# Gates and output products of two query groups, placed between the score sets of the attention

**Profiler page.** How to read it: one execution, slowest core, us unless ns; L and a number is a source line. 1 busy time by engine, 2 the same in 40 slices (tenths; PEclk the granted TensorE clock), 3 DMA queues, 4 the chain that set the end, 5 groups by cost and what they waited for, 6 DMA issues and landing times.

```text
span 1129.8 us, 20230 instructions; the slowest of 8 cores (1125.9 to 1129.8 us)
## 1 busy us (share of the span) xinstructions
PE 1046.7 (93%) x6869; PEld 509.7 (45%) x6869; DVE 494.6 (44%) x765; ACT 514.7 (46%) x608; POOL 233.2 (21%) x379
## 2 busy tenths in 40 slices
PE   1499999899999999999999999999999999999993
PEld 0244444555555554444444444444444444444441
DVE  5438867455322223454733443115544734333114
ACT  2467674999999995324611111113223611111112
POOL 1117410000011112214311111342113411111331
PEclk9999999999999999999999999999999999999997
DMA  8996130000055447994675554458993575554416
GB/s 158 186 173 156 42 61 10 2 1 2 11 76 77 64 73 112 176 197 64 84 101 76 76 77 64 68 82 129 193 209 58 75 103 77 78 77 64 68 31 149
DMA packets 69328, 101.16 MB, mean 90 GB/s; under 512 B 20976, under 2 KB 28656, under 8 KB 69232
## 3 DMA queue, kind: packets, MB, share of 16 engines
q0 software_dynamic: 41024, 68.99, 42.3%
q1 hardware_dynamic: 23168, 29.05, 11.0%
q10 hardware_dynamic: 5040, 1.84, 0.8%
HBM read 153.21 MB, written 8.39 MB: 143 GB/s over the span
## 4 chain that ended last, share of the span: by engine, by line
PE 84%; ACT 9%; DMA 4%; issue 2%; DVE 0%; SPq 0%; POOL 0%; POOLq 0%; ACTq 0%; DVEq 0%
PE psb L1143 25%; PE psb L899 21%; PE psb L1156 13%; PE psb L1030 7%; PE psb L966 5%; DMA KV<-w_ada_c 3%; ACT U L1258 3%; PE psb L1010 3%; PE psb L1054 3%; ACT xha L1258 3%; ACT sqa L1258 2%; PE psb L1083 2%; PE psb L931 1%; DMA U<-x_t 1%; PE psb L904 1%
## 5 line engine op out<-in xcount | busy, mean ns | idle before, releaser
L1030 PE MATMUL psb<-U,KV 128*128 128x512 bf16 x512 | 138.0, 377 | 20.4 <-ACT sqa L1258 6.6
L1143 PE MATMUL psb<-U,KV 128*128 128x512 bf16 x640 | 139.4, 379 | 0.0
L1188 ACT ACTIVATE tt<-psb 128x512 f32<-128x512 f32 x93 | 55.1, 596 | 183.4 <-PE psb L1143 116.8
L1562 DVE SCALAR_TENSOR_TENSOR U<-psb,small,U 128x512 f32<-128x512 f32 x64 | 48.0, 750 | 148.7 <-PE psb L1156 124.6
L1143 PEld LDWEIGHTS psb<-U,KV 128*128 128x128 bf16 x640 | 62.6, 98 | 75.5
L1143 PE MATMUL psb<-U,wr 128*128 128x512 bf16 x432 | 94.5, 379 | 0.0
L1258 ACT ACTIVATE U<-psb 128x1536 bf16<-128x1536 f32 x57 | 84.4, 1480 | 2.8 <-PE psb L1054 2.5
L1258 ACT ACTIVATE xha<-psb 128x1536 bf16<-128x1536 f32 x57 | 84.4, 1480 | 2.3 <-PE psb L1054 1.9
L1258 ACT ACTIVATE sqa<-psb 128x1536 bf16<-128x1536 f32 (+1 forms) x57 | 84.0, 1474 | 1.2 <-PE psb L1054 1.1
L1188 ACT ACTIVATE wq<-psb 128x512 f32<-128x512 f32 x50 | 29.6, 597 | 113.0 <-PE psb L1143 74.3
L1300 ACT ACTIVATE U<-U 128x512 bf16<-128x512 f32 x32 | 20.1, 629 | 130.5 <-DVE U L1562 130.5
(11 more groups left out here) (206 smaller groups left out, 1581.7 us busy)
## 6 DMA issues: line engine op xcount, KB each, us to landing
KV<-w_gu_c POOLq DMA_DIRECT2D x44, 256.0 KB, 4.7
U<-x_t SPq DMA_DIRECT2D x32, 256.0 KB, 8.1
wr<-w_ada_c POOLq DMA_DIRECT2D x32, 256.0 KB, 7.4
U<-x_t SPq DMA_DIRECT2D x16, 512.0 KB, 20.9
out<-U SPq DMA_DIRECT2D x29, 256.0 KB, 7.8
wr<-w_gu_c POOLq DMA_DIRECT2D x28, 256.0 KB, 4.6
KV<-w_ada_c POOLq DMA_DIRECT2D x4, 1024.0 KB, 32.4
KV<-w_gate_c POOLq DMA_DIRECT2D x16, 256.0 KB, 8.0
```

Of the source, the lines that this page charges most:

```text
L1030: m = e.matmul(bank(3 * (n % 2) + j - 3 * n), kT[:, hd, kt * 128:(kt + 1) * 128], qT[:, hd, :], start=True, stop=True)
L1143: m = e.matmul(bank(b), w[:, k, :], m2T[:, k, hcol(g)], start=(k == 0), stop=(k == 7))
L1188: e.activation(out=tiles[i], in_=bank(T.bank[label][0]), func=AF.Tanh, scale=0.5).then_inc(s[sem], 1)
L1562: e.scalar_tensor_tensor(out=x1[:, c, hcol(g)], in0=bank(T.bank[label][0]), scalar=ghT[:, col:col + 1], in1=x1[:, c, hcol(g)], op0=ALU.mul ...
```

**Timings so far.**

| what | value |
|---|---|
| median of 3 runs | 1131.32 us (1129.26 to 1131.84) |
| profiled execution | 1131.39 us, span 1129.8 us |
| TensorE matmul busy | 1046.7 us (93% of the span) |
| ScalarE busy | 514.7 us (46%) |
| VectorE busy | 494.6 us (44%) |
| exponential of a set of three tiles | 1480 ns each |
| tanh of one gate (128x512) | 596 ns each |
| granted TensorE clock, all cores | 0.993 to 0.995 |

**Reference program.**

```python
y_a = mla_attention(q_nope, q_rope, k_nope, k_rope, v) @ w_attn_o[l]   # 8 heads
u, u_gate = jnp.split(conv_in, 2, axis=-1)
z = u * jax.nn.sigmoid(u_gate)
z = depthwise_conv(z, w_dw[l], b_dw[l])
z = jax.nn.silu(layer_norm(z, g_conv_ln[l], b_conv_ln[l]))
y_b = z @ w_conv_out[l]
g_a, g_b = jnp.split(gate_logits, N_BRANCH, axis=-1)      # h @ w_in, 2 x 1024 columns
merged = jax.nn.sigmoid(g_a) * y_a + jax.nn.sigmoid(g_b) * y_b
x = x + gate_m * (merged @ w_out[l])
```

**Modification.** Of the attention's 512 tiles the first 45 sets stay at three tiles; from then on sets of three (banks 0 to 2) and two tiles (banks 3 and 4) take turns, and bank 5 joins 6 and 7. These three banks rotate between the output products of a head, the fills and the pieces. The gates and output products of groups 0 and 1 are a queue of 64 pieces (ga, wao, gb, wco for each of 8 chunks of 2 groups); a budget of 1.2 products per tile says when one goes in, whole, between the scores of set n+2 and the output products of set n. Their weights are loaded for each group through the ring of four weight buffers. SiLU and its copies move into the first 45 sets, the modulation vectors into the first eight heads in portions of two, and buffers are moved to make room.

```diff
-NTR = (NKT + 2) // 3
+WIDE = 45
+NTR = WIDE + 2 * ((NKT - 3 * WIDE) // 5) + ((NKT - 3 * WIDE) % 5 + 2) // 3
+RATE = 1.2
...
+def start_of(n):
+
+    m = n - WIDE
+    return 3 * n if m <= 0 else 3 * WIDE + 5 * (m // 2) + 2 * (m % 2)
...
+    def side_bank(values, lag=1):
+
+        b = idle_bank()[1]
+        if values:
+            if side["values"]:
+                side["ready"][side["values"]] = side["at"] + 1
+            side["values"] = b
+        else:
+            side["ready"][b] = side["at"] + lag
+        return b
...
+    def piece(label, k0, k1, nk):
+
+        kind, g, c = label
+        if k0 == 0:
+            t.attention.add(label)
+            t.use(label, side_bank(False))
+            side["open"] = t.bank[label][0]
+            if kind == "ga":
+                t.gate_weights(g, c)
+            if kind in ("ga", "gb"):
+                fills[(kind, "t")] = t.ring("q", label, NT)
+        t.order.append(("pc", label, k0, k1))
...
-    parts = [("zn", j, i) for j in range(8) for i in range(3)]
-    for i, part in enumerate(parts):
-        put(1 + i // 2, 4 if i % 2 == 0 else 13, part)
+    for j in range(8):
+        for step, part in ((0, ("zn", j, 0)), (3, ("zn", j, 1)), (6, ("zn", j, 2)), (10, ("zt", j)), (13, ("zy", j))):
+            put(0, 20 + 10 * j + step, part)
...
-    for i in range(8):
-        put(15 + 2 * i, 14, ("mods", i + 1))
+    for i in range(16):
+        put(i // 2, 19 if i % 2 else 14, ("mods", i + 1))
...
+    queue = [((kind, g, c), 0, nk) for g in range(2) for c in range(8) for kind, nk in (("ga", 8), ("wao", 4), ("gb", 8), ("wco", 4))]
...
     for n in range(NTR):
         if n + 2 < NTR:
             t.order.append(("S", 0, n + 2))
...
+        budget += RATE * len(tiles_of(n)) if n >= WIDE else 0
+        for label in at.get(n, []):
+            atom(label, None)
+            budget -= {"qh": 2, "tr": 1}.get(label[0], 0) if n >= WIDE else 0
+        while queue and budget >= queue[0][2] // 2:
+            label, k, nk = queue[0]
+            take = nk
+            if k == 0 and budget < 12 and (idle_bank()[0] > n or next_head_lacks_a_bank(n)):
+                break
+            piece(label, k, k + take, nk)
+            budget -= take
+            queue[0] = (label, k + take, nk)
+            if k + take == nk:
+                queue.pop(0)
         for j in tiles_of(n):
             if j % 16 == 0:
-                t.use(("pvh", j // 16), 6 + j // 16 % 2)
+                t.use(("pvh", j // 16), side_bank(True))
+                t.attention.add(("pvh", j // 16))
         t.order.append(("PV", 0, n))
...
                     if g == 0:
-                        e.wait_ge(s["pv"], NKT)
+                        e.wait_ge(s["cma"], 15)
                     e.activation(out=tz, in_=zc[:, 2 * g:2 * g + 2, :], func=AF.Tanh).then_inc(s["zt"], 1)
```

More of the change, by code:

```diff
@@ L45 @@
 VK = NH * VH
-NTR = (NKT + 2) // 3
-FILL = (6, 7)
+WIDE = 45
+NTR = WIDE + 2 * ((NKT - 3 * WIDE) // 5) + ((NKT - 3 * WIDE) % 5 + 2) // 3
+RATE = 1.2
 SIDE = (1, 3, 5)
@@ L51, with group_of @@
 LATE = ("tr", "ga", "gb", "wao", "wco", "wo", "g", "u", "d", "st1", "st2")
+def start_of(n):
+    m = n - WIDE
+    return 3 * n if m <= 0 else 3 * WIDE + 5 * (m // 2) + 2 * (m % 2)
 def tiles_of(n):
-    return range(3 * n, min(3 * n + 3, NKT))
+    return range(start_of(n), min(start_of(n + 1), NKT))
+def group_of(j):
+    return [n for n in range(NTR) if j in tiles_of(n)][0]
 class Table:
@@ L77, in __init__ @@
         self.back = None
+        self.gates = []
+        self.attention = set()
     def up(self, sem, by=1):
@@ L129, in weight, with gate_weights @@
         ends.append(event)
+    def gate_weights(self, g, c):
+        self.weight(("ga+", g, c), self.full(("ga", g, c)))
+        self.weight(("wab+", g, c), None)
+        self.weight(("gb+", g, c), None)
+        self.gates.append((g, c))
     def late_weight(self, label):
@@ L238, in front_order @@
         t.weight(("qa", 0, i), None)
-    t.rings["w"] += [None, None]
+    t.rings["w"] += [None, ("xh", 32)]
     for c in range(8):
@@ L379, in bank_of, with idle_bank, next_head_lacks_a_bank @@
         return b
+    side = {"ready": {6: 0, 7: 0}, "values": None, "open": None, "at": 0}
+    def idle_bank():
+        return min((n, b) for b, n in side["ready"].items() if b not in (side["values"], side["open"]))
+    def next_head_lacks_a_bank(n):
+        begins = [m for m in (n, n + 1) if any(j % 16 == 0 for j in tiles_of(m))]
+        b = idle_bank()[1]
+        rest = [r for x, r in side["ready"].items() if x not in (b, side["values"])]
+        return bool(begins) and min(rest) > begins[0]
+    def side_bank(values, lag=1):
+        b = idle_bank()[1]
+        if values:
[5 more added lines that the diff above has]
+        return b
     def atom(label, banks):
@@ L386, in atom @@
             return
-        t.use(label, bank_of(banks))
-        if label == ("qh", 1, NH - 1):
-            t.rings["w"][3] = t.full(label)
+        t.use(label, bank_of(banks) if banks else side_bank(False))
+        if not banks:
+            t.attention.add(label)
         if label == ("tr", NG - 1, 3):
@@ L392, in atom @@
         if kind == "mods":
-            for j in range(12 + 4 * g, 16 + 4 * g):
+            for j in range(14 + 2 * g, 16 + 2 * g):
                 t.weight(("mod", j), t.up("mod"))
+    def piece(label, k0, k1, nk):
+        kind, g, c = label
+        if k0 == 0:
+            t.attention.add(label)
+            t.use(label, side_bank(False))
[5 more added lines that the diff above has]
+        t.order.append(("pc", label, k0, k1))
+        if k1 < nk:
+            return
+        side["ready"][side["open"]] = side["at"] + (2 if nk == 8 else 1)
+        side["open"] = None
+        t.order.append(label)
+        if kind == "gb":
+            t.rings["w"][-1] = t.full(label)
+        if kind == "wco":
+            t.rings["w"][-2] = t.full(label)
+            t.mt[label] = t.up("mt")
+            for x in ("ga", "gb"):
+                t.ends("q", fills[(x, "t")], t.mt[label])
     def late(label, loads=()):
@@ L411, in placed @@
         if last and kind == "wco":
[L412 to L416, removed]
+            t.ends("lw", fills[("wab", h, c)], t.full(label))
         if last and kind == "d":
@@ L424, in placed @@
             t.mt[label] = event
-            if h:
-                t.ends("p", fills[("ga", "t")], event)
+            t.ends("p", fills[("ga", "t")], event)
             t.ends("p", fills[("gb", "t")], event)
@@ L435, in late_tile @@
         if n < NTP:
-            freed = None if n < 3 else t.free(("qh", NG - 1, NH - 1))
+            freed = [x for i, x in enumerate(t.rings["q"]) if i % NT == n][-1] if n < NT else t.free(("qh", NG - 1, NH - 1))
             t.tile[("p", label)] = (n, freed)
@@ L442, in mark @@
             t.order.append((kind, g, c))
[L444 to L463, removed]
     def last_stage(h):
         a, b = 2 * h, 2 * h + 1
-        if h == 0:
-            gates_apart(a, b)
         finals = [(g, c) for g in (a - 2, a - 1) for c in range(8)] if h else []
@@ L482, in last_stage @@
             late(("wo", a, c), [("wo", h, c)])
+            if h == 0 and c == 0:
+                atom(("tr", NG - 1, 3), LAST)
         done = 0
@@ L529, in put @@
     def put(head, kt, label):
-        at.setdefault((16 * head + kt) // 3, []).append((head, label))
-    parts = [("zn", j, i) for j in range(8) for i in range(3)]
-    for i, part in enumerate(parts):
-        put(1 + i // 2, 4 if i % 2 == 0 else 13, part)
+        at.setdefault(group_of(16 * head + kt), []).append(label)
+    for j in range(8):
+        for step, part in ((0, ("zn", j, 0)), (3, ("zn", j, 1)), (6, ("zn", j, 2)), (10, ("zt", j)), (13, ("zy", j))):
+            put(0, 20 + 10 * j + step, part)
     for hd in range(2, NH):
@@ L539, in plan @@
             put(8 * g + hd - 2, 11, ("qh", g, hd))
-    for i in range(8):
-        put(15 + 2 * i, 14, ("mods", i + 1))
+    for i in range(16):
+        put(i // 2, 19 if i % 2 else 14, ("mods", i + 1))
     for H in range(1, NH * NG - 1, 2):
         put(H + 1, 6, ("tr", H // NH, H % NH // 2))
+    queue = [((kind, g, c), 0, nk) for g in range(2) for c in range(8) for kind, nk in (("ga", 8), ("wao", 4), ("gb", 8), ("wco", 4))]
+    t.rings["q"] = [("zsl", 8)] * NT
+    budget = 0
     for n in range(NTR):
@@ L548, in plan @@
             t.order.append(("cm", 0, 0))
-        for head, label in at.get(n, []):
-            atom(label, (7 - head % 2,))
+        if n == WIDE:
+            side["ready"][5] = n
+        side["at"] = n
+        budget += RATE * len(tiles_of(n)) if n >= WIDE else 0
[12 more added lines that the diff above has]
+                queue.pop(0)
         for j in tiles_of(n):
             if j % 16 == 0:
-                t.use(("pvh", j // 16), 6 + j // 16 % 2)
+                t.use(("pvh", j // 16), side_bank(True))
+                t.attention.add(("pvh", j // 16))
         t.order.append(("PV", 0, n))
```

(96 more changed lines are left out.)

**Predicted.** ScalarE was taken to bound the attention, TensorE the gates and the mixed stretch. A gain of 23 us less 8.5 (tanh), 10 (pieces) and 1 (weights) left some 4, so 1127 us, 8 times in 10 between 1114 and 1139.

**Effect.** The edit cost 1.0% of the run time.

The changed kernel takes 1142.86 us (median of 4 runs, 1141.69 to 1143.63) against 1131.54 us (median of 4 runs; the median ahead of the prediction is of 3), a ratio of 1.0104 with a 95% interval of 1.0086 to 1.0121: 11 us slower. The profiled execution has a span of 1141.5 us against 1129.8.

The account below looks back on a forecast made before the run.

Parts of the forecast that it names:

- the term of 8.5 us for the convolution branch's SiLU: First 45 attention sets: eight tanh of 1.06 us each, moved from gates where ScalarE was free, cost 8.5 us more.
- The way to a slower kernel that the prediction named: First 45 sets: VectorE's packed operations hold tanh and exponentials, 8.5 becomes 14; pieces 10 becomes 16; 1139 us; slower 0.27.
- the 10 of the forecast: Mixed attention: whole pieces between two sets starve ScalarE and delay later scores, 0.15 us on each of 64, 10 us.
- The term of 1 us for the output projection's weights: Attention's end: the output projection's first weights find their buffers free only then, costing about 1 us.
- The 23 us that the prediction read off the attention's idle time: Last 377 tiles: gates laid into the attention take 227 us instead of 250, 23 us less at best.

**Why the prediction was wrong.**

The forecast was 1127 us, a net gain of 4; the kernel took 1142.86.

The main cause of the slower time is the first 45 sets of the attention, 25.7 us longer (88.6 us against 62.9, the median of the cores). The step that failed is the term of 8.5 us for the convolution branch's SiLU in these sets, and with it the modulation fills moved into the same sets, for which the sum had no term. The forecast counted ScalarE's eight tanh as the whole cost, and as far as ScalarE's own work goes it was right: with the SiLU product moved six tiles back and the modulation vectors left out, the sets took 72.7 us, 9.8 over before, which are 8.4 us of tanh, a table load of 1.28 us and little else. The other 15.9 us are a ring of waits over three engines: VectorE came to the SiLU product before ScalarE had done the tanh and stood still (12.2 us in all), and its operations go on in order; with it stood everything that frees the one spare PSUM bank; TensorE, wanting that bank for a query head, a transpose or one of 16 modulation fills, waited up to 3.2 us at a time; and with no new scores ScalarE idled 16.4 us. With the SiLU product alone put six tiles later, all work kept, the sets took 75 to 79 us and the kernel was some 5 us faster than before on cores 0 to 3, the only ones compared (1123.4 against 1128.4). With the vectors alone left out the sets took 76 to 78 us. So some 12 and 11 of the 15.9 us go with either alone: about 7 need the hold and the fills together. What share of the waits TensorE's lower clock has was not separated; two cores with a granted clock of 0.92 and 0.88 in these sets took 88.4 us each. The Trainium skill, "DVE: scalar operands, raw-bit mode, write accounting and state across instructions", section "5. Flops that outlive an instruction", says that "The DVE's queue is one in-order queue"; the trace agrees (DVE is VectorE): a query head that TensorE had finished at 223.98 us, and that needs nothing of the tanh, was read out of its bank only at 227.09, behind the SiLU product, which had waited 2.35 us for the tanh, and one more SiLU operation.

The way to a slower kernel that the prediction named, VectorE together with the tanh in these sets, at 1139 us, was near in time by luck and had the direction reversed: it let VectorE hold the tanh, while the tanh held VectorE (ScalarE waits for VectorE nowhere in these sets), and it had no bank in it. It also charged the pieces 6 us more than the 10 of the forecast; TensorE's waits for ScalarE among the pieces are some 4 us in all.

The term of 1 us for the output projection's weights, whose buffers come free only as the attention ends, was also too small: they came 4.1 us late on the slowest core. A wait of this kind stayed in every run with all the work kept, on most cores; what would remove it was not tried. The weights of the first gate were in no term, and they came 6.7 us late, which makes 10.8 us together. The loading of x in six transfers, set free by the SiLU copies, had begun 1.65 us ahead of them; with those loads alone held back the first gate's wait fell to 0.5 to 0.9 us on cores 0 to 3, where it had been 2.9 to 6.0, and these cores ended some 5 us earlier (1135.2 us against 1138.7 to 1142.1).

Two terms came out better. The pieces were charged 10 us for starving ScalarE, so that the stretch from the 46th set to the output projection, in which scores and pieces are mixed, would win 13 us. It won 23.9 on the core with hardly a wait for weights (250.7 us against 274.6): TensorE works through but for those 4 us, and ScalarE keeps up with sets of two and three tiles. The 23 us that the prediction read off the attention's idle time were really there. And the end of the kernel, from the output projection's norm on, was 4.7 us shorter on the slowest core, for which the prediction had no term: the last output transfers land sooner there (of the three that end it, a median of 4.1 us against 8.8). That the cores now end further apart and so write less at once would fit, but was not tested.

The sum on the slowest core: 25.8 lost in the first sets, 22.5 won by the pieces, 10.8 lost to weights, 4.7 won at the end, and 2.3 by which this core came later to its first exponential: 11.7 us, as the spans say.

**What to carry to other kernels.**

When work is moved between engines, look at who stands in front of it: an operation that waits at the head of an in-order engine delays all that stands behind it, and if that engine also frees a buffer shared with the limiting engine, its wait can reach the critical path, as waits of 2 us did here. Place the consumer so far behind its producer that the result is there when it is reached; here six tiles were worth 12 us. And when a stage is moved forward, look at what its end sets free: here a bulk transfer that started 1.65 us ahead of a small urgent one made it late.

**What the runs showed of the hardware.**

- With six transfers of 512 KB issued on another queue from 1.65 us ahead of a 256 KB load, the load was waited for until 12 us after its issue, where 4.8 us is the median time to landing of these loads. With the six issued from 1.4 us behind it, it was waited for 0.4 us.
- With TensorE waiting 2 to 3 us at a time (15.3 of 20 us busy) its granted clock was 0.83 to 0.84 over 60 us (a mean of its two levels, 1.2 and 2.4 GHz), and after an idle of 6.7 us a whole gate ran at the lower level, 0.43 us a product instead of 0.22.
- On the slowest core ScalarE has one table load, of 1.28 us, between 190 and 300 us, ahead of the first tanh of the convolution branch; the later changes between exponential and tanh have none.
